# Grouping the four token blocks of a decoder trunk as one and three instead of two and two

## The diff under test

Group 0 is now block 0 alone and group 1 is blocks 1, 2 and 3. The weight ring has 3 slots instead of 4, and temporaries that lay in a scratch of 3,840 floats per partition share the buffers `mix`, `probs` and `probs_t`, with 1,920 floats left for the rest; buffers that hold a group (`a_t`, `mix`) grow to three blocks. Of the memory products one instead of two is made before block 0's attention. In the routing a head has `nb + 2` places, so 3 in group 0 and 5 in group 1; no pairs of group 0 are late, and the pairs of blocks 2 and 3 are chosen in 16 late places after the last group's routing. `EARLY` stays at 8, so that the loops begin at head 16 instead of 24.

```diff
--- before.py
+++ after.py
@@ -28,7 +28,7 @@
 
 SEQ, D = 512, 1024
 NBLK = SEQ // P
-GROUPS = ((0, 1), (2, 3))
+GROUPS = ((0,), (1, 2, 3))
 GMAX = max(len(g) for g in GROUPS)
 DC = D // P
 H, NOPE, ROPE, VD = 8, 64, 32, 64
@@ -40,7 +40,8 @@
 XH, XD = 4, 256
 PH, KEYS, TOPK = 8, 128, 16
 CW = 256
-W_SLOTS = 4
+W_SLOTS = 3
+MEM_FIRST = 1 if len(GROUPS[0]) == 1 else 2
 ROWS = 12
 UNROLL = 3
 BANKS = 5
@@ -54,7 +55,7 @@
 EARLY = 8
 FINAL_FROM = NBLK * PH - 2
 LAG = 2
-SCRATCH = 3840
+SCRATCH = 1920
 EPS = 1e-6
 NEG = -1e30
 LOW = -3.0e38
@@ -112,7 +113,7 @@
     for g in range(len(GROUPS)):
         out += [(g, "in", c) for c in range(3)]
         memory = [(g, kind, h) for h in range(XH) for kind in ("xk", "xv")] if g == 0 else []
-        out += memory[:1] + [(g, "uq", 0), (g, "uq", 1), (g, "ukv", 0)] + memory[1:]
+        out += memory[:MEM_FIRST] + [(g, "uq", 0), (g, "uq", 1), (g, "ukv", 0)] + memory[MEM_FIRST:]
         for h in range(RH):
             out += [(g, "qk", h), (g, "vg", h)]
         out += [(g, "o", c) for c in range(4)]
@@ -183,7 +184,7 @@
 
 LATE = (0, 1, 2, 3, 5, 7, 9, 11)
 assert UNROLL * 2 * TOPK % ROWS == 0
-assert all(len(g) == 2 for g in GROUPS)
+assert all(len(g) <= 2 for g in GROUPS[:-1])
 
 
 class Head:
@@ -221,8 +222,8 @@
 
     nb = len(GROUPS[g])
     kinds = (["mp"] * 3 + (["pre"] * 2 + ["mla"] * H) * nb + ["ret"] * (RH * nb) + ["gap"] * 3 + ["add"] * 4
-             + ["gap"] + ["x"] * (XH * nb) + ["gap"] + ["add"] * 4 + ["gap"] * 2 + ["choose"] * (4 * PH))
-    return kinds + ["late"] * PH if g == len(GROUPS) - 1 else kinds
+             + ["gap"] + ["x"] * (XH * nb) + ["gap"] + ["add"] * 4 + ["gap"] * 2 + ["choose"] * ((nb + 2) * PH))
+    return kinds + ["late"] * (PH * (nb - 1)) if g == len(GROUPS) - 1 else kinds
 
 
 def step_plan():
@@ -231,7 +232,10 @@
 
 
 
-    places = [[(g, i, SHARES[kind]) for i, kind in enumerate(places_of(g))] for g in range(len(GROUPS))]
+    def share(g, kind):
+        return SHARES[kind] * (len(GROUPS[g]) / 2 if kind in ("mp", "add") else 1)
+
+    places = [[(g, i, share(g, kind)) for i, kind in enumerate(places_of(g))] for g in range(len(GROUPS))]
     starts = [places_of(g).index("choose") + 3 for g in range(len(GROUPS))]
     plan = {(g, i): range(0) for of_group in places for g, i, _ in of_group}
     for g, blocks in enumerate(GROUPS):
@@ -256,10 +260,17 @@
 
 
     last = len(GROUPS) - 1
-    out = {(g + 1, i): (h, GROUPS[g][1]) for g in range(last) for h, i in enumerate(LATE)}
+    out = {(g + 1, i): (h, GROUPS[g][1]) for g in range(last) if len(GROUPS[g]) == 2 for h, i in enumerate(LATE)}
     first = places_of(last).index("late")
-    out.update({(last, first + h): (h, GROUPS[last][1]) for h in range(PH)})
+    out.update({(last, first + j * PH + h): (h, b) for j, b in enumerate(GROUPS[last][1:]) for h in range(PH)})
     return out
+
+
+def key_slot(h, b):
+
+    blocks = next(g for g in GROUPS if b in g)
+    j = b - blocks[0]
+    return 1 + h + PH * (j - 1) if j else 0
 
 
 class Signal:
@@ -351,32 +362,33 @@
                                 **dict(zip(names, shape)))
 
 
-        mp = cut(GMAX, QR + KVR + ROPE)
-        lora_t = cut(5, P)
+        mp = mix[:, :, D - (QR + KVR + ROPE):]
+        lora_t = probs[:, 1:3, :].rearrange("p a b -> p (a b)")[:, 0:5 * P].rearrange("p (c n) -> p c n", c=5)
         k_cat = cut(H, QK)
         q_cat = cut(H, QK)
 
-        q_t = scratch[:, GMAX * (QR + KVR + ROPE):][:, 0:H * P].rearrange("p (h n) -> p h n", h=H)
+        q_t = scratch[:, 0:H * P].rearrange("p (h n) -> p h n", h=H)
 
         rot_a, rot_b = probs_t[:, 0, 0:256], probs_t[:, 1, 0:256]
         kpe = sb("kpe", [P, ROPE])
 
         at[0] = 0
         ret_in = cut(3, 4 * RD)
-        ret_qk = cut(3, 2 * RD)
-        ret_qk_t = cut(2, 2 * RD)
-        ret_s = cut(2, RD)
-        ret_kz = cut(2, RD)
         ret_gate = cut(3, RD)
-        ret_e = cut(RD)
+        flat = probs[:, :, :].rearrange("p a b -> p (a b)")
+        ret_qk = flat[:, 0:6 * RD].rearrange("p (a b) -> p a b", a=3)
+        ret_s = flat[:, 6 * RD:8 * RD].rearrange("p (a b) -> p a b", a=2)
+        ret_kz = flat[:, 8 * RD:10 * RD].rearrange("p (a b) -> p a b", a=2)
+        ret_e = flat[:, 10 * RD:11 * RD]
+        ret_qk_t = probs_t[:, :, 256:512]
 
         at[0] = 0
         xq_t = cut(2, 2, GMAX * P)
-        rest = cut(2, KEYS)
-        square = cut(D)
-
-        key_s = sb("key_s", [P, 1 + PH, 2, TOPK])
-        key_i = sb("key_i", [P, 1 + PH, 2, TOPK], U32)
+        rest = probs_t[:, 0, 0:2 * KEYS].rearrange("p (a b) -> p a b", a=2)
+        square = flat[:, 0:D]
+
+        key_s = sb("key_s", [P, 1 + PH * (GMAX - 1), 2, TOPK])
+        key_i = sb("key_i", [P, 1 + PH * (GMAX - 1), 2, TOPK], U32)
         hit = sb("hit", [P, 2, TOPK, TOPK])
         cand = hit[:, 0, :, :]
         best = sb("best", [P, TOPK])
@@ -609,8 +621,9 @@
 
 
                 for j, b in enumerate(blocks):
-                    if g == 0:
-                        memory_product(j)
+                    if g == 0 and j == 0:
+                        for n in range(MEM_FIRST):
+                            memory_product(n)
                     pe.wait_ge(lora_normed.sem, b + 1)
                     for i, n in ((0, 3), (1, 2)):
                         tl = open_tile(("lora_t", b, i))
@@ -657,8 +670,8 @@
                             pe.wait_ge(*tile("s", b, i).free)
                             tl = open_tile(("p_t", b, i))
                             turn_over(tl, lambda c: probs[:, i % (LAG + 1), c * P:(c + 1) * P], b + 1)
-                        if g == 0 and b == blocks[-1] and h < 2 * XH - 2:
-                            memory_product(h + 2)
+                        if g == 0 and b == blocks[-1] and h < 2 * XH - MEM_FIRST:
+                            memory_product(h + MEM_FIRST)
                         if h > LAG:
                             i = h - LAG - 1
                             pe.wait_ge(*tile("p_t", b, i).free)
@@ -785,7 +798,7 @@
                             for _ in range(1 if j else 3):
                                 hook(g)
 
-            for _ in range(PH):
+            for _ in range(PH * (len(GROUPS[-1]) - 1)):
                 hook(len(GROUPS) - 1)
             experts(later)
             for b in GROUPS[-1]:
@@ -986,8 +999,9 @@
                     link(nc.scalar.activation(lora[:, 0, 1:2], lora[:, 0, 0:1], ACT.Sqrt, bias=eps, scale=1.0 / QR))
                     link(nc.scalar.activation(lora[:, 1, 1:2], lora[:, 1, 0:1], ACT.Sqrt, bias=eps, scale=1.0 / KVR),
                          lora_std)
-                    if g == 0:
-                        empty_memory(j)
+                    if g == 0 and j == 0:
+                        for n in range(MEM_FIRST):
+                            empty_memory(n)
                     for i, n in ((0, 3), (1, 2)):
                         tl = tile("lora_t", b, i)
                         act.wait_ge(*tl.full)
@@ -1028,8 +1042,8 @@
                             tl = tile("p_t", b, i)
                             act.wait_ge(*tl.full)
                             empty(tl, probs_t[:, i % 2, 0:(b + 1) * P], tl.ap[:, 0:(b + 1) * P])
-                        if g == 0 and b == blocks[-1] and h < 2 * XH - 2:
-                            empty_memory(h + 2)
+                        if g == 0 and b == blocks[-1] and h < 2 * XH - MEM_FIRST:
+                            empty_memory(h + MEM_FIRST)
                         if h < H:
                             hook(g)
 
@@ -1124,9 +1138,9 @@
                     if h >= 1:
                         hook(g)
                         gates(h - 1, blocks[0])
-                        for _ in range(3):
+                        for _ in range(nb + 1):
                             hook(g)
-            for _ in range(PH):
+            for _ in range(PH * (len(GROUPS[-1]) - 1)):
                 hook(len(GROUPS) - 1)
 
             def head_steps(head):
@@ -1247,7 +1261,7 @@
                     expert_step(Head(n), n // PH, step)
                 if (g, place[0]) in late:
                     h, b = late[(g, place[0])]
-                    choose_pairs(h, b, 1 + h)
+                    choose_pairs(h, b, key_slot(h, b))
                 place[0] = place[0] + 1 if (g, place[0] + 1) in plan else 0
 
             def take_sum(b):
@@ -1495,9 +1509,10 @@
                     hook(g)
                     choose_pairs(h, blocks[0], 0, between=lambda: hook(g))
                     hook(g)
-                    choose_keys(h, blocks[1], 1 + h)
-                    hook(g)
-            for _ in range(PH):
+                    for b in blocks[1:]:
+                        choose_keys(h, b, key_slot(h, b))
+                        hook(g)
+            for _ in range(PH * (len(GROUPS[-1]) - 1)):
                 hook(len(GROUPS) - 1)
 
             for b in GROUPS[-1]:
```

## The program it belongs to

```python
h = h + hybrid_mixer(rmsnorm(h, g_mix), ...)      # latent attention (8 heads) || retention (4 heads), w_in, w_o
h = h + memory_cross_attention(rmsnorm(h, g_xattn), rmsnorm(mem, g_mem), w_xq, w_xkv, w_xo)
a = rmsnorm(h, g_ffn)
q = (a @ w_pq).reshape(T, PEER_HEADS, 2, 128)
s = jnp.einsum('thpd,pkd->thpk', q, sub_keys)      # 2 x 128 key scores for each head
top_s, top_i = lax.top_k(s, 16)
best_s, best_c = lax.top_k((top_s[:, :, 0, :, None] + top_s[:, :, 1, None, :]).reshape(T, 8, 256), 16)
expert = i1 * 128 + i2;  gate = softmax(best_s)
act = gelu(einsum('thkd,td->thk', u_experts[expert], a))
h = h + einsum('thk,thkd->td', gate * act, v_experts[expert])
return rmsnorm(h, g_final)
```

## Baseline

| | before |
|---|---|
| median of 3 timed runs | 2090.2 us (2087.45 to 2091.36) |
| profiled execution, its own time | 2068.68 us |
| span of its core | 2066.4 us |
| granted TensorE clock, mean | 0.806 |
| PE busy | 1251.2 us (61%) |
| DVE busy | 1419.2 us (69%) |
| ACT busy | 372.6 us (18%) |
| POOL busy | 1222.3 us (59%) |
| moved by DMA | 621.92 MB, mean 301 GB/s |
| L1218, a dot product with a u row (DVE) | 512 times, mean 1225 ns |
| L1235, a v row added into `h_sb` (DVE) | 256 times, mean 1286 ns |
| L484, a v row through a diagonal (PE) | 1024 instructions, mean 684 ns, 548.2 us in all (17 us a head) |
| L683, retention's projections, products of 256 columns (PE) | 512 instructions, two to a product, mean 385 ns |

### Its profile

The page is one execution under the profiler, slowest core; times in us unless marked ns, Lnnn a source line. Parts: engine busy times, 40 slices in busy tenths (PEclk is TensorE's granted clock), DMA queues, the critical chain, the costliest instruction groups (busy, mean ns, idle before and its releaser), DMA issues. The chain is left out here.

```text
span 2066.4 us, 17787 instructions
## 1 busy us (share of the span) xinstructions
PE 1251.2 (61%) x4342; PEld 810.3 (39%) x4342; DVE 1419.2 (69%) x3044; ACT 372.6 (18%) x916; POOL 1222.3 (59%) x1092
## 2 busy tenths in 40 slices
PE   7899889465566477886767866644433333443333
PEld 6588777342343233664545544422211111111111
DVE  1214322799889977877766677889888985665666
ACT  4421122011123232221112111111110110000101
POOL 0000000576556777766767776777777777777775
PEclk9899999777778688997988978777766666777677
DMA  6233222799878899998999998999999999999997
GB/s 222 82 123 123 102 92 103 293 364 323 281 261 309 319 357 348 355 347 331 401 331 381 355 400 323 352 321 340 329 322 340 339 323 338 387 370 334 336 376 308
DMA packets 165981, 621.92 MB, mean 301 GB/s; under 512 B 23184, under 2 KB 23440, under 8 KB 156944
## 3 DMA queue, kind: packets, MB, share of 16 engines
q0 software_dynamic: 147456, 536.94, 70.7%
q1 hardware_dynamic: 18448, 84.06, 10.9%
HBM read 618.83 MB, written 2.10 MB: 300 GB/s over the span
## 5 line engine op out<-in xcount | busy, mean ns | idle before, releaser
L484 PE MATMUL bank<-rows,diag 128*128 128x512 f32 x1024 | 548.2, 684 | 617.6 <-ACT diag L911 435.7
L1551 POOL DMA_INDIRECT rows<-in_u_experts,stage_u x512 | 605.7, 1183 | 227.4 <-issue 133.8
L1551 POOL DMA_INDIRECT rows<-in_v_experts,stage_v x512 | 589.9, 1152 | 217.5 <-issue 137.8
L1218 DVE CUSTOM_DVE_ANT_0 rows<-rows,t_cur 128x1024 f32<-128x1024 f32 x512 | 607.0, 1225 | 88.4 <-DMA rows<-in_u_experts,stage_u 82.3
L484 PEld LDWEIGHTS bank<-rows,diag 128*128 128x128 f32 x1024 | 211.3, 218 | 919.2 <-issue 383.8
L1235 DVE SCALAR_TENSOR_TENSOR h_sb<-rows,pick_w,h_sb 128x1024 f32<-128x1024 f32 x256 | 329.3, 1286 | 142.0 <-DMA rows<-in_v_experts,stage_v 135.2
L1544 POOL COPY stage_u<-expert 128x16 uint32 (+1 forms) x32 | 13.8, 432 | 383.5 <-DVE expert L1324 383.4
L562 PE MATMUL bank<-a_t,w_ring 128*128 128x256 f32 x768 | 175.6, 389 | 8.9 <-DVE a_t L1184 4.8
L562 PEld LDWEIGHTS bank<-a_t,w_ring 128*128 128x128 f32 x768 | 149.9, 196 | 34.6 <-issue 14.2
L548 PE MATMUL bank<-w_ring,a_t 128*128 128x256 f32 (+1 forms) x704 | 151.5, 377 | 2.8 <-DVE a_t L1184 2.5
L548 PEld LDWEIGHTS bank<-w_ring,a_t 128*128 128x128 f32 x704 | 132.1, 193 | 23.3 <-issue 6.7
(11 more groups left out here) (146 smaller groups left out, 1205.3 us busy)
## 6 DMA issues: line engine op xcount, KB each, us to landing
w_ring<-in_w SPq DMA_DIRECT2D x70, 1024.0 KB, 7.0
rows<-in_u_experts,stage_u POOLq DMA_INDIRECT x512, 6.2
rows<-in_v_experts,stage_v POOLq DMA_INDIRECT x512, 6.2
w_ring<-in_w SPq DMA_DIRECT2D x4, 576.0 KB, 5.5
h_sb<-in_x SPq DMA_DIRECT2D x4, 512.0 KB, 5.9
out<-h_sb SPq DMA_DIRECT2D x4, 512.0 KB, 6.5
w_ring<-in_w SPq DMA_DIRECT2D x2, 640.0 KB, 8.6
rows<-in_mem SPq DMA_DIRECT2D x2, 512.0 KB, 14.4
```

The source lines that it names most:

```text
L484: ins = pe.matmul(banks[SUM_BANK + i][:, :], diag[:, nth_pick, :], rows[:, s, i * 512:(i + 1) * 512], start=start, stop=stop)
L1218: nc.vector.tensor_tensor_reduce(out=rows[:, s, :], in0=rows[:, s, :], in1=t_cur[:, :], scale=1.0, scalar=0.0, op0=ALU.mult, op1=ALU.add, ...
L1551: nc.gpsimd.indirect_dma_start(rows[:, s, :], None, table[0], bass.IndirectOffsetOnAxis(ap=stage[:, k:k + 1], axis=0)).then_inc(row_in[s], 16)
```

## Measured

Slower: a run takes 5.6% more time than it did.

The changed kernel takes 2206.06 us (median of 4, 2197.9 to 2208.68) against 2088.82 us for the kernel before on the same chip: a ratio of 1.0557, 95% interval 1.0522 to 1.0592. It is slower by 5.6%.

A forecast was written before the change was run, and what follows sets the result against it. DMA bound the kernel before; the change would leave DMA idle in the three-block trunk and make the second routing DVE-bound. Second routing at 855, plus 515 and 761, gave 2131 us profiled, about 2150 measured, range 2075 to 2230.

The forecast's parts named there:

- Slower, and why: Whole kernel: 2150 us, slower, range 2075 to 2230; chances: slower 0.80, faster 0.17, within 0.2% 0.03.
- The main cause: Three-block trunk: only 8 heads, not 16, can be gathered before the second group's routing, leaving DMA time idle.
- The price of a head: Trunk between the routings: 17 us of TensorE work per head, seven heads raising 320 us to 440, at 88% busy 500.
- the second term: First routing to second: an estimated 115 us for block 0's routing, then 500 us for the trunk of three blocks.
- the three-block trunk: Between the routings: 320 us of TensorE work, 440 with seven heads, 500 at 88% busy; second routing near 855 us.
- The earlier start: Ahead of the first routing: 200 us of PE work at 83% busy takes 240 us, 110 us earlier.
- The longer last routing: Second group's routing: DVE's other 154 us rise to 231 for three blocks; about 515 us for eight heads, DVE-bound.
- The loops: Expert loops at the end: 16 heads instead of 8 run there, taking 761 us.

## Looking back

### Why the prediction was right, and where its sum was off

- **Slower, and why.** The forecast was 2150 us, slower, against a measured 2206.06 us (5.6% slower). The main cause is the one it named: the gathers have too few heads to run while the trunk runs. With one block in group 0, 8 heads instead of 16 can be gathered between the first routing and the second, so 8 more run in the loops. Two runs show the size from both sides: the grouping of one and three, given 16 heads there (block 0's twice, none for block 1), took 2096.4 us, 0.9% above the kernel before; the kernel before, held to 8 heads there, took 2163.39 us, 4.2% above it. So about 4.2 to 4.7 of the 5.6 points are the missing heads. DMA stood as idle as forecast, with a share of 0.67 while block 0's eight heads run, against 0.89 and 0.94 for the first two sets of eight heads before. The trunk need not be one of three blocks for that: the two-block trunk starved the gathers as well when it had 8 heads.
- **The price of a head.** In the loops eight heads take 381 to 397 us. Beside trunk and routing, eight more or fewer change the stretch by 276 us (three blocks) or 290 us (two blocks). A head that moves out of the trunk into the loops so costs 12 to 15 us net (the stretches after the trunk grow by 393 and by 385 us), 117 and 95 us for eight. The prediction did not price this difference. It took the trunk as TensorE work with 17 us of expert matmuls for each head on top, at 88% busy; by that rule eight more heads would add some 155 us, where they added 276. The rule fits the changed kernel (PE was busy 87% from 355 to 920.7 us), but not with sixteen heads there, where PE was busy 70% from the first token load to the third. That it came close was luck in part: only the case with few heads had to be priced.
- **The sum, term by term.** The marks are the first query product of each routing, block 2's token load and the end. The forecast was 240 us to the first routing, 615 from there to the second (115 for block 0's routing and 500 for the trunk of three blocks), 515 to block 2's heads and 761 for sixteen heads in the loops: 2131 us in the profile. Measured were 230.8, 689.9, 507.6 and 778.1 us, 2206.4 in all. So the 75 us that are missing lie in the second term. The 2150 us that were named as the measured time are nearer only because some 20 us were added to the sum, the distance of the median before from its profiled execution; for the changed kernel there is no such distance (a span of 2206.4 us, a median of 2206.06).
- **The step that missed: the three-block trunk.** The prediction gave it 320 us of TensorE work, 440 with seven heads, in 500 us, and put the second routing at 855 us. Its first query product came at 920.7 us. From 355 us, where the prediction let the trunk begin, to there it is 566 us instead of 500, with PE busy 490 us instead of 440, 101 of it for the experts; the other 9 of the 75 us lie ahead of 355 us, in block 0's routing. The cause is the size of the trunk in the kernel before. The prediction took 586 us of TensorE work between the routings, less an estimated 110 for the first routing's products and 272 for sixteen heads, and was left with 204 us. In the profile those products are busy 59.5 and 9.4 us (queries and key scores), and the expert matmuls in that stretch 250 us; that leaves 268 us for two blocks. In the changed kernel the same count gives 553 less 45 less 116, or 392 us for three blocks, 1.47 times the 268 and 72 us above the forecast of 320. The experts' part was smaller than forecast (101 us for 119), so that 50 us of TensorE work came on top of the 440; at 87% busy they make 58 of the 66 us by which this part was longer.
- **The earlier start.** Forecast: 110 us earlier, from 200 us of TensorE work. Measured: the first routing begins 121 us earlier and the first gather 126 us (250.8 instead of 376.7 us), and up to 252 us PE is busy 202 us. This term held. It is no gain by itself, since block 1's trunk and routing only move behind the first gather. The grouping of one and three with 16 heads beside the trunk shows it: its gathers begin 121 us earlier than in the kernel before, its first sixteen heads take 984 us instead of 895 (+89), and the third eight, beside a routing of three blocks, 466 instead of 407 (+59). With 1 us more for the last eight that is 28 us more in all.
- **The longer last routing.** The forecast was 515 us, bound by VectorE. Measured by the same marks, from the routing's first query product to block 2's token load, it is 508 us, with VectorE busy 449 us, against 448.5 us before with VectorE busy 393. With block 3's choosing left out (65 us of VectorE work) the eight heads beside this routing took 426 us instead of 468, and DMA was busy 0.91 of the time instead of 0.86; the kernel took 2177.25 us, ratio 1.0477 instead of 1.0557 to the kernel before, with intervals that overlap. So the term held, and VectorE is the bound in part: of 65 us taken off it 42 came back.
- **The loops.** Forecast 761 us for sixteen heads, measured 778 (381 + 397) from block 2's token load to the end. The prediction shows no working for 761; twice the 386 us of the last eight heads before would be 772.
- **The smaller ring and the shared buffers** are not where the loss comes from: with two blocks in each group, and these two things as in the changed kernel, the time was 2077.75 us, ratio 1.0024 (0.9986 to 1.0061). With three blocks in a group their cost was not measured by itself; it could be a part of the 0.9% that is left with 16 heads beside the trunk.

The Trainium skill, Perfetto Trace Analysis, section Optimization Strategy, says of kernels with several regimes, where the most contended engine changes over time, that interleaving the regimes may improve performance. This case's trace agrees and shows the limit: done one after the other, eight heads (399 us) and the three-block trunk (444 us) make 843 us, interleaved 708 us, so a third of the heads' time is hidden.

### What to carry to other kernels

When a stream of transfers runs beside a computation, cut the span at points between which equal parts of the stream are done (here 256 gathers) and compare the stretches; the average over the span hides which one is starved. An earlier start of the stream pays only if there is enough of it ready for the whole stretch in front of the next source: count what is available in each stretch before the buffers are rearranged. And price a unit of the stream twice, beside the other work (here 34 to 36 us a head) and alone (48 to 50 us); the difference times the units moved is the cost of a plan.

### What the runs showed of the hardware that was not expected

- The overlap of gathers and trunk is much poorer than the busy shares suggest. In the stretch of 708 us PE is busy 81%, VectorE 62% and DMA 67%; no engine is full, and yet eight more heads lengthen it by 276 us, and PE then is busy 70%. What of that is waiting between engines that take their steps in one fixed order, and what is PE's own work, was not separated.
- With block 0's heads planned beside its own routing and the trunk's first three places only, its 256 gathers took 399 us at a DMA share of 0.95, hardly more than in the loops (381 to 397 us): the choice of one block's keys and pairs, and those first products, hid behind the gathers almost wholly.
- The granted TensorE clock, a mean over times at its two levels of 1.2 and 2.4 GHz, was 0.93 in the trunk alone, where PE was busy 394 of 444 us, 0.88 in the 708 us with eight heads, and 0.72 to 0.73 in the loops, where PE was busy 139 us of 381 and of 397.
